# Each of GpSimd's four gate spread operations waits for the one ahead of it

## The diff under test

Ahead of each of the four spread operations GpSimd now waits until the semaphore that the spreads themselves raise has the count of all spreads before it. The operations, their order and their data are the same; the wait of the first spread of a unit is on the last spread of the unit before.

```diff
                 for i in range(2):
-                    for own in (slice(0, e // 2), slice(e // 2, e)):
+                    for half, own in enumerate((slice(0, e // 2), slice(e // 2, e))):
+                        past(pool, s["upto_ready"], 4 * u + 2 * i + half)
                         pool.tensor_tensor(to[0:rows, i, own], each(upto[0:rows, 0:rows], e // 2),
                                            wide(g_parts[0:rows, i, own].bitcast(F32), rows), ALU.mult)\
                             .then_inc(s["upto_ready"], 1)
```

## The program it belongs to

```python
g = -jnp.exp(a_log) * jax.nn.softplus(a_raw + dt_bias)
bcum = jnp.cumsum(blocks(g), axis=-1)
diff = bcum[..., :, None] - bcum[..., None, :]
dec_strict = jnp.exp(jnp.where(idx[:, None] > idx[None, :], diff, -jnp.inf))
dec_incl = jnp.exp(jnp.where(idx[:, None] >= idx[None, :], diff, -jnp.inf))
M = beta[..., :, None] * jnp.einsum('bnhid,bnhjd->bnhij', k, k) * dec_strict
sol = lax.linalg.triangular_solve(M + jnp.eye(chunk), rhs, left_side=True, lower=True)
```

## The kernel as it stood

| what | value |
|---|---|
| time, median of 3 runs | 752.14 us (751.51 to 752.59) |
| time of the profiled execution | 753.03 us |
| its span on the slowest core (core 6) | 751.3 us |
| spans of the 8 cores | 733.9 to 751.3 us |
| TensorE matmul busy | 679.6 us (90%) |
| VectorE busy | 467.9 us (62%) |
| ScalarE busy | 416.0 us (55%) |
| GpSimd busy | 227.1 us (30%) |
| spread L1000, 128x512, x32 | 33.7 us, 1081 ns each |
| convolution L1517, 128x256, x204 | 128.0 us, 627 ns each |
| in the chain that ended last | PE 41%, VectorE 25%, ScalarE 14%, GpSimd 3% |

### Profiler output for the unedited kernel

How to read it: one execution, slowest core, us unless ns; L and a number is a source line. 1 busy time by engine, 2 the same in 40 slices (tenths; PEclk the granted TensorE clock), 3 DMA queues, 4 the chain that set the end, 5 groups by cost and what they waited for, 6 DMA issues and landing times.

```text
span 751.3 us, 16919 instructions; the slowest of 8 cores (733.9 to 751.3 us)
## 1 busy us (share of the span) xinstructions
PE 679.6 (90%) x6712; PEld 649.9 (87%) x6712; DVE 467.9 (62%) x980; ACT 416.0 (55%) x950; POOL 227.1 (30%) x413
## 2 busy tenths in 40 slices
PE   2858889999999999999979978997999999999995
PEld 2858879989899898898979878877999999999995
DVE  3773657647568476685776738368966666665441
ACT  5659584574664937656367473355554444436441
POOL 3042614425236252360554764134500000000000
PEclk9989888878888999999999999899999999999998
DMA  8703150120400304001033332016545555555531
GB/s 206 254 2 113 15 165 12 44 82 12 125 13 12 115 13 132 13 13 58 11 96 93 89 97 85 31 29 176 195 154 184 174 182 172 174 178 195 187 116 59
DMA packets 56519, 76.53 MB, mean 102 GB/s; under 512 B 39256, under 2 KB 41304, under 8 KB 54520
## 3 DMA queue, kind: packets, MB, share of 16 engines
q1 hardware_dynamic: 56440, 75.45, 32.8%
HBM read 72.02 MB, written 3.42 MB: 100 GB/s over the span
## 4 chain that ended last, share of the span: by engine, by line
PE 41%; DVE 25%; ACT 14%; issue 10%; DMA 4%; POOL 3%; SPq 1%; DVEq 0%; ACTq 0%; POOLq 0%
PE bank L1871 9%; PE bank L1872 8%; PE bank L1873 8%; DVE kv L1805 5%; DVE work L1517 4%; ACT kv L1382 4%; PE bank L1990 2%; PE bank L1977 2%; PE bank L2109 2%; DMA work<-w_kv 1%; ACT m_sb L1261 1%; DMA x<-x_prefix 1%; PE bank L2067 1%; DVE work L1584 1%; DVE work L1671 1%
## 5 line engine op out<-in xcount | busy, mean ns | idle before, releaser
L1871 PE MATMUL bank<-x,kv 128*128 128x260 f32 (+3 forms) x1048 | 321.6, 307 | 31.4 <-DVE kv L1506 14.9
L1872 PE MATMUL bank<-x,kv 128*128 128x260 f32 (+3 forms) x1048 | 309.6, 295 | 0.0
L1873 PE MATMUL bank<-x,kv 128*128 128x260 f32 (+3 forms) x1048 | 309.6, 295 | 0.0
L1871 PEld LDWEIGHTS bank<-x,kv 128*128 128x128 f32 x1048 | 209.1, 200 | 36.9 <-DVE kv L1506 14.9
L1872 PEld LDWEIGHTS bank<-x,kv 128*128 128x128 f32 x1048 | 209.6, 200 | 0.5 <-issue 0.2
L1873 PEld LDWEIGHTS bank<-x,kv 128*128 128x128 f32 x1048 | 209.0, 199 | 0.0
L1517 DVE SCALAR_TENSOR_TENSOR work<-cin_sb,cols_sb,work 128x256 f32<-128x256 f32 (+1 forms) x204 | 128.0, 627 | 38.4 <-ACT work L1151 27.0
L1805 DVE TENSOR_TENSOR kv<-kv 128x1024 fp32r<-128x1024 f32 (+1 forms) x68 | 88.9, 1325 | 60.6 <-ACT kv L1382 60.5
L1382 ACT ACTIVATE kv<-kv 128x1024 fp32r<-128x1024 f32 (+1 forms) x80 | 88.5, 1116 | 15.6 <-PE bank L1873 11.9
L1151 ACT ACTIVATE work<-cin_sb,cols_sb 128x256 f32<-128x256 f32 (+1 forms) x68 | 34.7, 510 | 106.0 <-DVE cin_sb L1477 105.8
L985 POOL TENSOR_TENSOR x<-x 128x520 fp32r<-128x520 f32 (+1 forms) x28 | 36.7, 1311 | 143.4 <-ACT x L1138 143.2
(11 more groups left out here) (253 smaller groups left out, 1067.8 us busy)
## 6 DMA issues: line engine op xcount, KB each, us to landing
kv<-w_items SPq DMA_DIRECT2D x66, 512.0 KB, 3.8
kv<-w_down SPq DMA_DIRECT2D x16, 704.0 KB, 4.7
x<-x_tokens SPq DMA_DIRECT2D x8, 1024.0 KB, 9.9
x<-x_prefix SPq DMA_DIRECT2D x6, 1040.0 KB, 7.2
work<-w_kv SPq DMA_DIRECT2D x8, 512.0 KB, 8.8
x<-x_own SPq DMA_DIRECT2D x1, 1120.0 KB, 6.6
out_y<-x SPq DMA_DIRECT2D x4, 272.0 KB, 2.2
x<-x_prefix SPq DMA_DIRECT2D x4, 260.0 KB, 5.9
```

The lines of the kernel that those rows point to most:

```text
L1871: pe.matmul(out, w_h, x_h, start=start, stop=False)
L1872: pe.matmul(out, w_h, x_l, start=False, stop=False)
L1873: return pe.matmul(out, w_l, x_h, start=False, stop=stop)
```

## On the chip

New time over old: 0.9936, so faster.

The kernel became faster: the ratio of the new times to the old is 0.9936, with a 95% interval of 0.9908 to 0.9965. On the 752.14 us of before that is 4.8 us (2.6 to 6.9), or about 747.3 us. The medians of all 20 runs of each kernel, 750.2 and 752.68 us, lie closer together because 8 of the 20 new runs had one die at a lower clock (0.80 to 0.94 on its slower cores): the ratio leaves such runs out, and the mean core spans given further on leave out such dies (a clock under 0.945 on one of their cores). The profiled execution took 749.44 us, its span 747.7 us on core 3; lines behind the edit have moved down by one.

A forecast was written before the change was run, and what follows sets the result against it. Most of the layer was taken as TensorE-bound, with the chain through VectorE around a spread. 3.2 us from stalls in some four units, less 0.3 us for the sample unit, gave about 3 us: 749.0 us, range 744.5 to 752.3.

The forecast's parts named there:

- VectorE is held for as long as GpSimd's operations follow each other, although GpSimd is mostly idle: Beside four back-to-back spreads (4.03 us), three VectorE operations take 5.36 us instead of 1.53, though GpSimd idles 70%.
- The waits put a gap behind each spread and cost GpSimd about 0.3 us a unit: Between GpSimd's spreads: gaps of 0.08 us; three, with the lost overlap, cost GpSimd about 0.3 us a unit.
- The products on the spreads start several microseconds later in units 0 to 7, so the wider spreads cost nothing there: TensorE's matrix products on GpSimd's result, units 0 to 7: start several microseconds later, against 0.3 us added a unit.
- VectorE and GpSimd alternate, as in the first unit, which gives VectorE 7 to 17 us back: Beside the spreads, VectorE waits about 1.0 us for one; gains 1 to 2.5 us in each of seven units.
- Most of it does not reach the end; 0.8 us in each of some four units is left, less 0.3 us: about 3 us, 749.0 us: TensorE's filling products hide most of VectorE's gain; stalls on the chain leave 3.2 us, less 0.3 us for the sample unit.
- The term of 3.2 us: Gain where the chain runs through VectorE's stall: some four units at 0.8 us each.
- The sample unit's short spread costs 0.3 us: In the sample unit, TensorE awaits the short spread's result, so its waits cost 0.3 us of the gain.
- The other side, a gap too short for VectorE to enter,: Between spreads, only waits remain: 0.3 us in the chain of a few units, about 753 us; slower 0.06.

## Looking back

### Why the prediction was right

The main cause of the measured gain is that VectorE no longer stands still while GpSimd runs four spreads end to end. Before, a convolution of about 0.5 us that met them took 2.0 to 4.3 us in 55 of 56 meetings (8 cores, units 1 to 7); after the change none took over 1.4 us, and the kernel took 0.9936 of its time (0.9908 to 0.9965). With the same work in one unbroken operation, which held VectorE about as long as before, the time stayed (0.9998, with an interval of 0.9967 to 1.0029), and the mean span of a core fell by only 1.7 us. With the four operations kept and let apart in another way, by a wait already met or by an empty instruction, the times were 0.9929 and 0.9949, and the mean span of a core fell by 4.7 and 5.0 us.

Point by point:

- *VectorE is held for as long as GpSimd's operations follow each other, although GpSimd is mostly idle.* Right. In units 1 to 7 the convolution, with two tensors in SBUF, stood still for 2.0 to 4.3 us in 55 of 56 meetings, and the drain with one input in PSUM took its 0.43 us beside the spreads. The hold went on over up to four instructions of 1.0 us each: the convolution of 4.33 us met all four.
- *The waits put a gap behind each spread and cost GpSimd about 0.3 us a unit.* Right in kind, low in size: the gaps in the chain are 0.07 us, but once VectorE joins in, a unit's four spreads take 4.4 to 4.8 us instead of 4.03.
- *The products on the spreads start several microseconds later in units 0 to 7, so the wider spreads cost nothing there.* This step missed for unit 1: TensorE starts these products 0.05 us after the last spread on every core, before and after. There the change's cost is on the path. In units 2 to 7 there are 0.5 to 5.2 us between the two, in unit 0 over 9 us.
- *VectorE and GpSimd alternate, as in the first unit, which gives VectorE 7 to 17 us back.* Right in kind, at the low end in size: three convolutions beside a spread took 3.1 to 3.5 us on one core where they had taken 5.36 on another, and the convolutions' busy time, averaged over the cores, fell by 7.6 us (125.5 to 117.9). The first unit alternated before and gained nothing.
- *Most of it does not reach the end; 0.8 us in each of some four units is left, less 0.3 us: about 3 us, 749.0 us.* The time came out within the measurement: 4.8 us, with an interval of 2.6 to 6.9. The share did not: 4.8 of the 7.6 us is more than half, not the smaller part, though the low end of the interval would be a third. The term of 3.2 us was low: with the waits in unit 7 alone the mean span of a core fell by 1.2 us (0.3 to 2.1), with the waits in units 0 to 6 alone by 3.9 (3.0 to 4.8), 5.1 us together; which of units 1 to 6 bring how much is not resolved. Worked out from the records, TensorE's idle time in the 14 us from the start of the spreads, as medians over the cores, fell from 5.2 to 2.5 us over units 2 to 7 together and rose from 2.7 to 3.4 us in unit 1. That accounts for less than half of 4.8 us; where the rest reaches the end was not found.
- *The sample unit's short spread costs 0.3 us.* Right: its four operations take 1.15 us instead of 0.82, and TensorE starts on their result 0.05 us after the last.
- *The other side, a gap too short for VectorE to enter,* did not occur: it entered in all 56 meetings.

That the time came out so near owes something to luck: VectorE got back less than the middle of the 7 to 17 us, and a larger share of it reached the end. It also rested on one wrong detail of how it works. I took the gap, that is, the end of the spread ahead, for what lets VectorE in. With waits that had long been met the spreads started 1.00 us apart, as in the kernel before, until VectorE was in, and still it got in at 45 of 56 meetings; with an empty instruction it did at 47. With waits for the end of the spread ahead it got in at all 56.

### What to carry to other kernels

When two engines disturb each other, look for an operation that takes several times its usual time and ends when a run of the other engine's operations ends. Here a convolution of 0.5 us took 2.0 to 4.3 us and ended 0.3 us after the last spread; its stall counted as busy time (627 ns a convolution before, 583 after) and stood in no list of waits. The run of four GpSimd operations between which nothing waited was opened up by a wait on the one ahead, in all 56 meetings, without moving any work; each such wait set the next spread back by 0.11 us. What that is worth is only the part of VectorE's stall that the chain runs through: here some 5 of 8 us.

### What the runs showed of the hardware

- Four spreads that followed each other without waits held VectorE's convolution for 2.0 to 4.3 us, until the last of them had ended (55 of 56 meetings); a met wait or an empty instruction between them opened the run in most meetings (45 and 47 of 56), though the spreads still started 1.0 us apart until VectorE was in. All 20 exceptions (11 and 9) had the GpSimd operation ahead of the spreads held up, 0.3 to 0.5 us instead of 0.21, and no other meeting of these two runs had. Why that matters is open.
- Once VectorE had got in, the two went on alternating without a wait: in the first unit of the kernel before, where the spreads start 1.18 us apart instead of 1.00, and ahead of the fourth spread when only the third had a wait (52 of 56 meetings).
- One 128x2048 operation took 3.60 us, four of 128x512 took 4.03.
